# The gated-delta mixer's output stage: middle tiles first, no barrier ahead of it, its rows loaded during the last chunk, and its product in three passes over parts

### Which function is being tuned?

```python
T = D = 1024; heads, head_dim = 8, 128; experts = 16; capacity = 128
for layer in (0, 1):
    hn = rms_norm(x, norm_mix[layer])
    if layer == 0:                                   # gated_deltanet_mixer
        q, k, v, z, gates = projections of hn (convolution, silu on q, k, v; q, k normalized)
        o = scan_forward(q, k, v) + scan_backward(q, k, v)          # [T, 8, 128]
        o = o * rsqrt(mean(o * o, axis=-1) + 1e-6) * norm_w * silu(z)
        mix = o.reshape(T, D) @ w_out                # the stage that the change rewrites
    else:
        mix = conformer_conv_mixer(hn, ...)
    x = x + mix
    x = x + expert_choice_moe(rms_norm(x, norm_ffn[layer]), ...)    # router, top-k, 16 experts
return rms_norm(x, final_norm)
```

### Which lines change?

The barrier after the scan is taken out. `w_out` is loaded into a buffer of its own (`WOR`): its k-tiles 0, 1, 6, 7 from the end of the last step but one and 2 to 5 within the last one. ScalarE rounds each of its eight k-tiles to float32r (`WOH`), GpSimd subtracts four of them to get the rest (`WOL`), VectorE the other four. Tiles are taken in the order 3, 4, 2, 5, 1, 6, 0, 7; the rows of the first two are loaded within the last chunk. The transposed rows are split in the same way into `OTP`, and the product is the sum of high x high, high x low and low x high, each in float32r. The loops over tiles are unrolled. The first half of the router's product now waits for seven tiles of the normed stream in place of four.

```diff
+        WOL, WOH = (below.enter_context(nc.sbuf_tensor(f"out_{n}", [P, KT, D], F32R)) for n in ("low", "high"))
+        below.enter_context(nc.sbuf_tensor("below_out_parts", [P, 108 * K], F32))
+        OTP = below.enter_context(nc.sbuf_tensor("out_stream_parts", [P, 2, 2, KT, P], F32R))
+    with ExitStack() as below:
+        WOR = below.enter_context(nc.sbuf_tensor("out_raw", [P, KT, D], F32))
...
-    wo = tiles(0, KT, D)
-    of, ob, sz, og = (tiles(32 + 8 * i, 2, D) for i in range(4))
-    ot = [tiles(64 + 4 * u, KT, P) for u in range(2)]
-    sqd = part(72, D)
-    nw = part(76, P)
+    of, ob, sz, og = (tiles(64 + 8 * i, 2, D) for i in range(4))
+    sqd = part(188, D)
+    nw = part(192, P)
+    CENTRE_OUT = (3, 4, 2, 5, 1, 6, 0, 7)
+    WO_ORDER = (0, 1, 6, 7, 2, 3, 4, 5)
...
+        def d_load(n):
+            c = CENTRE_OUT[n]
+            if n < 2:
+                sp.wait_ge(o_stored[0], 16 * (c + 1))
+                sp.wait_ge(o_stored[1], 16 * (NT - c))
+                sp.wait_ge(c_dve, DVE_AT["xt5", 1, NT - 1])
+                sp.wait_ge(c_pe, PE_AT["xr", 1, NT - 2])
+            else:
+                sp.wait_ge(d_og, n - 1)
+            for dst, src in ((of, o_dir[0][c]), (ob, o_dir[1][c]),
+                             (sz, nat[c, :, H:2 * H, :].rearrange("p h n -> p (h n)"))):
+                sp.dma_start(dst[:, n % 2, :], src).then_inc(d_loaded[n % 2], 16)
...
+            if i == NT - 1:
+                d_load(0)
+                d_load(1)
+                sp.dma_start(nw, a["dn_norm_w"].partition_broadcast(P)).then_inc(nw_loaded, 16)
+                for d in range(2):
+                    sp.wait_ge(c_pe, PE_AT["ks", d, NT - 1])
+                sp.dma_start(WOR[:, 2:6, :], wo_rows[:, 2:6, :]).then_inc(wo_loaded, 16)
...
-        for d in range(2):
-            sp.wait_ge(c_pe, PE_AT["ks", d, NT - 1])
-            sp.wait_ge(c_pe, PE_AT["kv", d, NT - 2])
-        sp.dma_start(wo, a["dn_w_out"].rearrange("(k p) n -> p k n", p=P)).then_inc(wo_loaded, 16)
+            if i == NT - 2:
+                for d in range(2):
+                    sp.wait_ge(c_pe, PE_AT["p5", d, NT - 1])
+                    sp.wait_ge(c_pe, PE_AT["kv", d, NT - 2])
+                for lo, hi in ((0, 2), (6, 8)):
+                    sp.dma_start(WOR[:, lo:hi, :], wo_rows[:, lo:hi, :]).then_inc(wo_sides, 16)
...
         for d in range(2):
             sp.wait_ge(o_stored[d], 16 * NT)
-        sp.wait_ge(stage_done, 4 * 1)
-        def d_load(c, u):
-            for dst, src in ((of, o_dir[0][ds(c, 1)]), (ob, o_dir[1][ds(c, 1)]),
-                             (sz, nat[ds(c, 1), :, H:2 * H, :].rearrange("o p h n -> o p (h n)"))):
-                sp.dma_start(dst[:, u, :], src.rearrange("o p n -> (o p) n")).then_inc(d_loaded[u], 16)
-        sp.dma_start(nw, a["dn_norm_w"].partition_broadcast(P)).then_inc(nw_loaded, 16)
-        d_load(0, 0)
-        d_load(1, 1)
-        sp.wait_ge(d_loaded[0], 48)
         load_x(sp, a["x"])
         load_gain(sp, 1)
         norm_store_credits(sp)
-        with sp.Fori(1, NT // 2) as it:
-            for u in range(2):
-                c = it * 2 + u
-                sp.wait_ge(d_og, c + 1)
-                d_load(c, u)
+        for n in range(2, NT):
+            d_load(n)
...
+                for t in range(NT):
+                    c = CENTRE_OUT[t]
+                    sp.wait_ge(xs_done, t + 1 + before(n, "xs_done"))
+                    sp.dma_start(hn_d[l][c * P:(c + 1) * P, :], xs[:, t % 2, :]).then_inc(hn_stored[t % 2], 16)
+                    sp.dma_start(acc_d[l][c * P:(c + 1) * P, :], X[:, c, :]).then_inc(acc_stored[l], 16)
+            else:
+                norm_store(sp, n, hn_d[l], acc_d[l], acc_stored[l])
+            if l == 0:
+                sp.wait_ge(d_mm, NT)
...
-        stage_end(pool, 1)
+        for n, k in enumerate(WO_ORDER):
+            if n < 4:
+                pool.wait_ge(d_hi, n + 1)
+                pool.tensor_tensor(WOL[:, k, :], WOR[:, k, :], WOH[:, k, :], ALU.subtract).then_inc(wo_low, 1)
...
-        stage_end(act, 1)
-        act.sem_inc(d_ot, 1)
-        def d_step(c, u, now, prev):
-            if now:
-                act.wait_ge(d_sum, c + 1)
-                act.wait_ge(d_ss, c + 1)
-                act.activation(sqd, of[:, u, :], ACT.Square).then_inc(d_sq, 1)
-                act.wait_ge(d_ss, c + 2)
-                act.activation(ssd[:, u, :], ssd[:, u, :], ACT.Sqrt, scale=1.0 / P, bias=epsb).then_inc(d_rms, 1)
-                act.wait_ge(d_tp, c + 3)
-                act.wait_ge(d_mm, c + 1)
-                act.activation(ot[u], pair(0).rearrange("p (k n) -> p k n", k=KT), ACT.Copy).then_inc(d_ot, 1)
+        act.wait_ge(wo_sides, 32)
+        for d in range(2):
+            act.wait_ge(c_dve, DVE_AT["r", d, NT - 1])
+            act.wait_ge(c_pool, POOL_AT["intra", d, NT - 1])
+        for n, k in enumerate(WO_ORDER):
+            if n == 4:
+                act.wait_ge(wo_loaded, 16)
+            act.activation(WOH[:, k, :], WOR[:, k, :], ACT.Copy).then_inc(d_hi, 1)
+        for d in range(2):
+            act.wait_ge(o_stored[d], 16 * NT)
         act.sem_inc(sq_done, 1)
         act.sem_inc(ht_done, 2)
-        def d_norm(c, u):
-            if earlier(c, NT):
-                d_step(c, u, True, False)
-            if later(c, 2) and earlier(c, NT + 2):
-                act.wait_ge(d_add, c)
-                norm_tile(act, 1, c - 2)
-            if later(c, 4):
-                norm_evac(act, 1, c - 4, 2)
-        for c in range(4):
-            d_norm(c, c % 2)
...
+        def d_square(c, u):
+            act.wait_ge(d_sum, c + 1)
+            if c:
+                act.wait_ge(d_ss, c)
+            act.activation(sqd, of[:, u, :], ACT.Square).then_inc(d_sq, 1)
+        d_square(0, 0)
+        for c in range(NT + 4):
+            u = c % 2
+            if c < NT:
+                act.wait_ge(d_ss, c + 1)
+                act.activation(ssd[:, u, :], ssd[:, u, :], ACT.Sqrt, scale=1.0 / P, bias=epsb).then_inc(d_rms, 1)
+            if c < NT - 1:
+                d_square(c + 1, 1 - u)
+            if c < NT:
+                act.wait_ge(d_tp, c + 1)
+                if c >= 2:
+                    act.wait_ge(d_mm, c - 1)
+                act.activation(OTP[:, u, 0], pair(0).rearrange("p (k n) -> p k n", k=KT), ACT.Copy).then_inc(d_hi, 1)
+            if 2 <= c < NT + 2:
+                act.wait_ge(d_add, c - 1)
+                norm_tile(act, 1, c - 2, CENTRE_OUT[c - 2])
+            if c >= 4:
+                norm_evac(act, 1, c - 4, 2, x=CENTRE_OUT[c - 4])
...
-        stage_end(dve, 1)
-        dve.sem_inc(d_og, 2)
-        dve.sem_inc(d_ss, 1)
...
+        def wo_lows():
+            for n in range(4, KT):
+                dve.wait_ge(d_hi, n + 1)
+                dve.tensor_tensor(WOL[:, WO_ORDER[n], :], WOR[:, WO_ORDER[n], :], WOH[:, WO_ORDER[n], :], ALU.subtract
+                                  ).then_inc(wo_low, 1)
         dve.wait_ge(nw_loaded, 16)
+        def d_rows(c, u):
+            dve.wait_ge(d_sq, c + 1)
+            dve.tensor_reduce(ssd[:, u, :], heads(sqd), AX.X, ALU.add).then_inc(d_ss, 1)
+            dve.wait_ge(d_rms, c + 1)
+            dve.reciprocal(ssd[:, u, :], ssd[:, u, :]).then_inc(d_chain, 1)
+            dve.wait_ge(d_chain, c * 3 + 1)
+            dve.tensor_tensor(heads(of[:, u, :]), heads(of[:, u, :]),
+                              ssd[:, u, :].unsqueeze(2).to_broadcast([P, H, P]), ALU.mult).then_inc(d_chain, 1)
+            dve.wait_ge(d_chain, c * 3 + 2)
+            dve.tensor_tensor(heads(of[:, u, :]), heads(of[:, u, :]),
+                              nw.unsqueeze(1).to_broadcast([P, H, P]), ALU.mult).then_inc(d_chain, 1)
+            dve.wait_ge(d_chain, c * 3 + 3)
+            if c >= 2:
+                dve.wait_ge(d_tp, c - 1)
+            dve.tensor_tensor(og[:, u, :], of[:, u, :], sz[:, u, :], ALU.mult).then_inc(d_og, 1)
+        def d_both(c, u):
+            dve.wait_ge(d_loaded[u], 48 * (c // 2 + 1))
+            dve.tensor_tensor(of[:, u, :], of[:, u, :], ob[:, u, :], ALU.add).then_inc(d_sum, 1)
+        def d_low(c, u):
+            dve.wait_ge(d_hi, KT + c + 1)
+            dve.tensor_tensor(OTP[:, u, 1], pair(0).rearrange("p (k n) -> p k n", k=KT), OTP[:, u, 0], ALU.subtract
+                              ).then_inc(d_ot, 1)
+        def d_stream(p, w):
+            dve.wait_ge(d_mm, p + 1)
+            xt = X[:, CENTRE_OUT[p], :]
+            dve.tensor_tensor(xt, xt, pair(4 + 2 * w), ALU.add).then_inc(d_add, 1)
+        d_both(0, 0)
+        for c in range(NT + 3):
+            u = c % 2
+            if c < NT:
+                d_rows(c, u)
+            if c < NT - 1:
+                d_both(c + 1, 1 - u)
+            if c == 0:
+                wo_lows()
+            if c == 2:
+                dve.wait_ge(gain_loaded, 32)
+                for n in range(2):
+                    dve.wait_ge(s_x[n], 32)
+            if 2 <= c < NT + 2:
```

(157 more changed lines are left out.)

### Where does the old version spend its time?

One profiled execution on the slowest core, in us unless ns is written; L12 is line 12 of the kernel. 1 busy time (PEld: TensorE's weight loads), 2 busy tenths in 40 slices (PEclk: granted clock), 3 DMA queues, 4 the chain that ended last, 5 costly groups with the idle time before them and its releaser, 6 DMA issues.

```text
span 2759.7 us, 32947 instructions
## 1 busy us (share of the span) xinstructions
PE 2432.1 (88%) x11534; PEld 1919.0 (70%) x11534; DVE 1977.6 (72%) x2248; ACT 1582.1 (57%) x1875; POOL 509.8 (18%) x424
## 2 busy tenths in 40 slices
PE   5999999799994955999999968997794699999994
PEld 4777788699992424888888856774341588888883
DVE  4656488667763547999999945999315799999993
ACT  4767523354441233888888844554413488888883
POOL 0133200231210001111111005888000111111100
PEclk8999999799997987999999988998897799999997
DMA  3334322567747364999999950111114599999994
GB/s 114 96 120 132 108 86 82 183 197 222 224 128 274 126 236 162 382 395 395 396 395 396 380 181 25 37 31 70 65 72 175 206 379 397 396 395 397 395 381 157
DMA packets 223135, 620.05 MB, mean 225 GB/s; under 512 B 9792, under 2 KB 80960, under 8 KB 223040
## 3 DMA queue, kind: packets, MB, share of 16 engines
q1 hardware_dynamic: 213824, 585.22, 56.9%
q0 software_dynamic: 9216, 33.56, 4.9%
HBM read 543.11 MB, written 75.63 MB: 224 GB/s over the span
## 4 chain that ended last, share of the span: by engine, by line
PE 75%; DVE 14%; ACT 3%; DMA 3%; issue 2%; POOL 2%; SPq 0%; DVEq 0%; POOLq 0%; ACTq 0%
PE ps L2168 38%; PE ps L256 11%; PE ps L1990 8%; PE ps L2300 4%; PE ps L2108 4%; DVE ps L1793 4%; POOL arena L990 2%; DVE arena L1409 1%; PE ps L2234 1%; PE ps L397 1%; PE ps L1894 1%; PE ps L2158 1%; PE ps L2133 1%; PE ps L2187 1%; DVE idxu L1686 1%
## 5 line engine op out<-in xcount | busy, mean ns | idle before, releaser
L2168 PE MATMUL ps<-expert_high,expert_x_parts 128*128 128x512 f32 x2048 | 567.7, 395 | 15.5 <-DVE expert_x_parts L1724 15.5
L2168 PEld LDWEIGHTS ps<-expert_high,expert_x_parts 128*128 128x128 f32 x2048 | 386.7, 190 | 95.8 <-issue 11.2
L256 PE MATMUL ps<-stream_parts,weight_parts 128*128 128x512 f32 x1536 | 364.7, 395 | 0.1
L1245 ACT ACTIVATE expert_high<-expert_gate 128x1024 fp32r<-128x1024 f32 x272 | 286.2, 1061 | 88.9 <-PE ps L2168 79.7
L1719 DVE TENSOR_TENSOR expert_gate_low<-expert_gate,expert_high 128x1024 fp32r<-128x1024 f32 x272 | 319.6, 1219 | 16.2 <-ACT expert_high L1245 13.2
L256 PEld LDWEIGHTS ps<-stream_parts,weight_parts 128*128 128x128 f32 x1536 | 286.5, 188 | 62.7 <-issue 3.8
L1719 DVE TENSOR_TENSOR expert_up_low<-expert_up,expert_high 128x1024 fp32r<-128x1024 f32 x256 | 295.9, 1219 | 21.7 <-ACT expert_high L1245 21.7
L1990 PE MATMUL ps<-arena 128*128 128x128 f32 (+1 forms) x2464 | 293.5, 283 | 16.6 <-DVE arena L1534 7.7
L1990 PEld LDWEIGHTS ps<-arena 128*128 128x128 f32 x2464 | 289.4, 199 | 20.9 <-DVE arena L1534 9.6
L1245 ACT ACTIVATE expert_high<-expert_up 128x1024 fp32r<-128x1024 f32 x256 | 263.2, 1057 | 52.8 <-PE ps L2168 45.4
L2168 PE MATMUL ps<-expert_high,expert_hidden_parts 128*128 128x512 f32 x1024 | 286.6, 392 | 5.0 <-DVE expert_hidden_parts L1729 5.0
(11 more groups left out here) (229 smaller groups left out, 3411.9 us busy)
## 6 DMA issues: line engine op xcount, KB each, us to landing
expert_gate<-in_w_gate SPq DMA_DIRECT2D x64, 2048.0 KB, 11.5
expert_up<-in_w_up SPq DMA_DIRECT2D x64, 2048.0 KB, 10.3
expert_down<-in_w_down SPq DMA_DIRECT2D x60, 2048.0 KB, 11.2
arena<-nat SPq DMA_DIRECT2D x38, 512.0 KB, 5.8
arena<-in_w_in SPq DMA_DIRECT2D x32, 512.0 KB, 4.8
arena<-qk_t SPq DMA_DIRECT2D x28, 512.0 KB, 7.3
nat<-arena SPq DMA_DIRECT2D x24, 512.0 KB, 3.4
qk_t<-arena SPq DMA_DIRECT2D x16, 512.0 KB, 3.4
```

The costliest lines, as they stand in the source:

```text
L256: last = pe.matmul(out, lhs[:, a_, k, :], rhs(b_, k), start=(k == 0 and n == 0), stop=(k == KT - 1 and n == len(parts) - 1))
L1245: act.activation(HIGH[:, slot_of(kind, e, k), :], RAW[home(kind, e)][:, k, :], ACT.Copy).then_inc(ms["high"], 1)
L2168: last = pe.matmul(ps[:, bank + half_, :], lhs[:, x_, k, :], w_[:, half_ * HALF:(half_ + 1) * HALF], start=(k == 0 and n == 0), stop=(k == ...
```

### How long did it take before?

| | |
|---|---|
| device time, median of 3 | 2759.06 us (2758.97 to 2759.41) |
| profiled execution's own time | 2761.56 us |
| span of the profile | 2759.7 us |
| busy share of TensorE / its weight loads / VectorE / ScalarE / GpSimd | 88% / 70% / 72% / 57% / 18% |
| mean of one pass over 128x1024 float32 in the experts: ScalarE L1245 / VectorE L1719 | 1.061 us / 1.219 us |
| DMA: moved, mean rate | 620.05 MB, 225 GB/s |

### What happened to the run time?

Run time went down by 0.86%.

The changed kernel takes 2734.74 us (median of 4 runs, 2732.78 to 2737.6) against 2759.01 us before (median of 4 here): 24.3 us less, ratio 0.9914, 95% interval 0.9898 to 0.993. The prediction was 2720 us with a range of 2711 to 2731. The direction held; 15 of the forecast 39 us did not come. The profiled execution took 2737.6 us, with a span of 2735.8 us.

A forecast was written before the change was run, and what follows sets the result against it. The prediction took TensorE as the limit of the output-product stage once started, after starving behind the scan. From 2759 us it took 27 for eight faster products and 12 for the earlier start: 2720 us, 2711 to 2731 in 8 of 10 cases.

The forecast's parts named there:

- the forecast 39 us: Whole kernel: 27 us saved by eight output products and 12 us by the earlier start, from 2759 to 2720 us.
- TensorE is the limit once it has started: Output-product stage: TensorE busy without a gap from 867 to 988 us at clock 0.99, 15.5 us a tile.
- VectorE's work per tile fits under a tile's product: Output-product tiles: some 10.5 us of VectorE work fits, with little to spare, under a tile's 12.0 us including transposes.
- the rate of the product: Output product: 48 float32r records at 0.213 us each, about 10.3 us a tile; eight products save 27 us.
- the tail, which was put at no change: Router's end after the last output product: keeps its length, with top-k and experts shifting as a whole.
- the transfers in the last chunk, which were put at no cost: Scan's last chunk: its own loads are in by then, so the new transfers cost nothing.
- one more tile's transposes: Router's end: one more tile's transposes, then two halves of the product, with the length unchanged.
- 855 was forecast: Start of the first output product: at 855 us instead of 867.5.
- the 12 us that the forecast counted: Scan's end to first output product: 12 us gained as the 19.5 us wait gives way to ScalarE's 8.5 us rounding.
- The prediction gave it to rows and weight together: Start after the scan: with rows and w_out already there, the wait of 19.5 us behind the scan goes.
- The one way to less gain that the forecast named: Output-product tiles: less gain if VectorE or the stores of the normed rows pace them; no size or chance given.

### Why was the prediction right in direction and 15 us too low?

**What made the kernel faster.** The output product in three float32r passes takes 10.9 us a tile instead of 13.74. In the kernel before, TensorE was busy without a gap in this stage at clock 0.99, so what the eight products save comes straight off the total: from the first product's start to the last one's end 99.5 us instead of 120.05. With the product alone put back to float32 the kernel took 2757.98 us, ratio to the kernel before 0.9997, so the rest of the change is worth nothing that the time shows. In that run the first product starts 9.3 us sooner after the scan than before, but the products take 1.3 us more and the tail, the stretch from the last output product's end to the end of the router's product, 5.9 us more; 2.2 us remain (176.4 us from the scan's end to the router's end, 178.6 before). The forecast's point that TensorE is the limit once it has started, and that VectorE's work per tile fits under a tile's product, was right: VectorE is busy for 9.9 us of one tile's 12.05 us (the forecast said 10.5, though its eight passes of 1.2 us make 9.6), and TensorE waited for it once, 0.55 us, where VectorE's scaling of a normed tile had waited 4.81 us for a store of normed rows.

Three terms of the forecast's sum failed: the rate of the product, the tail, which was put at no change, and the transfers in the last chunk, which were put at no cost.

**Product too fast in the sum (4.4 us).** The prediction took 0.213 us for a float32r record of 512 columns, from a mean over the experts (60.0 us, 282 records). That mean held 32 transposes of 0.109 us. A run of 72 products alone in the same trace takes 16.34 us, 0.227 us each, and 48 of them 10.9 us, as measured. A tile's product was put at 10.3 us and its saving over eight tiles at 27 us; at 10.92 us it is 8 x 2.82 = 22.6 us, so 4.4 us of the forecast gain did not exist. The order of the operands is not the reason: with the two column halves innermost a tile's product was still 10.94 us. The Trainium skill, "TensorE: Matmul & The Clock Gate", section "Wait — 56ns, not 53.3ns?", states 215.7 ns for back-to-back matmuls of 512 columns at full clock; the float32r records here, with a weight load to each, took 227 ns, and the measurement decides. Whether the weight load is what makes the difference no run here shows. The Trainium skill, "FP8 and Floating Point Precision", section "TensorE Precision Notes", gives true float32 four passes through the array; the trace agrees in size, with 13.74/16 = 0.859 us for one float32 product, 3.8 times 0.227.

**Half clock and one wait (1.9 us).** The first product ran partly at clock 0.50 and took 12.71 us, 1.8 more than a later one; before, the first one took 14.30, 0.56 more than a later one, so 1.2 us net are lost there. The other 0.7 us is TensorE's one wait between products, 0.55 us, with the slower transposes behind it. Neither was in the sum.

**The tail was said to keep its length (5.4 us).** It grew from 19.3 to 24.7 us. The forecast counted "one more tile's transposes" and missed what the diff shows. In the outward order, tiles 0 and 7 come last, so the first half of the router's product, over tiles 0 to 3, can no longer fill the time in which the last norms are made. In both kernels VectorE's program takes the residual sum of the last tile, which waits for the last product, ahead of the scaling of the tile before it, and ScalarE evacuates an earlier norm behind the last tile's square. In the kernel before, this chain ran under the router's first half; now it stands ahead of it. TensorE idles 3.9 us, the granted clock over 958 to 966 us is 0.70, and the router's first half takes 8.52 us instead of 6.97. With tiles in the order 3, 4, 2, 1, 0, 5, 6, 7 and the first half behind the last product and one set of transposes, the tail was 19.3 us again and the kernel took 2729.06 us. The faster products are not the reason: with the product put back to float32 and the outward order kept the tail was 25.2 us.

**New transfers in the last chunk "cost nothing" (2.6 us).** They cost. The weight's 4 MB and both tiles' 3 MB are all issued within the last 18 us of the scan. The middle of the weight landed at 833.7, and ScalarE sat idle for it for 4.64 us; the scan's last output stores took 7.52 us instead of 3.43. ScalarE's square of the first rows, with which their way to the first product begins, stands behind both in its program. The first product started at 858.5, where 855 was forecast; measured from the scan's end, and against the 12 us that the forecast counted, 2.6 us are missing. With the second tile's rows issued behind those stores the first product started 26.0 us after the scan instead of 29.8, at 854.75. Moving the same rows only behind the weight freed the weight but not the stores, and the start gained 1.1 us. One more wait was left and not tried: the first tile's transposed parts and the whole split weight are ready at 851.0, but TensorE's program takes the second tile's transposes (856.6) ahead of the first product, as it did in the kernel before, and TensorE stands idle in between.

**The cause of the earlier start.** The prediction gave it to rows and weight together. With the rows loaded late again, the first product came 31.2 us after the scan instead of 29.8, so the rows' early load is worth 1.4 us; before the change the distance was 39.2. In that run the rows' transfer took 5.27 us instead of 14.66, with two tiles' rows issued together in both kernels. The kernel before issued the weight's 4 MB at 828.8 us, 3.4 us ahead of the rows. So the larger part comes from that weight no longer being in front of them. This is read from the traces: no run moved the weight alone. Nor did a run take out the barrier alone; in the kernel before SyncE issued its next load 0.05 us after the scan's last stores had landed, so no wait for the barrier shows ahead of the rows.

Added up: 39 forecast, minus 4.4 for the rate, 1.9 for clock and wait, 5.4 for the tail and 2.6 for the start (12 forecast, 9.4 measured) gives 24.7; the stretches gave 24.6 and the times 24.3. The one way to less gain that the forecast named, VectorE or the stores of the normed rows pacing the tiles, cost TensorE 0.55 us. The range failed because it allowed for that slower pace and not for a tail in which the order of tiles matters: in the run with the tail back at 19.3 us the kernel took 2729.06 us, inside the range of 2711 to 2731.

### What carries over to other kernels?

Take the rate of an instruction from an unbroken run of that instruction; a count over a window that mixes in short ones gives a rate that none has. When the order of work items changes, look at who consumes them: an order that starts early can leave the consumer without anything to do at the end, and an idle TensorE also pays in clock. Before moving transfers into a stretch, add up its bytes and ask which transfer in it gates the next stage: 1.5 MB that nobody needed yet held up stores and weights by about 4 us.

### What was not expected of the hardware?

Two orders of the same 48 float32r products, with the stationary operand changed at each record or at every second one, ran at the same 10.9 us; the trace has 48 weight loads in either, so a repeated operand was loaded again.

The same first product of 48 records, behind 10.3 us of idle TensorE and one set of transposes, took 11.56, 11.93, 12.56, 12.70, 12.71 and 12.86 us in six executions. The eight transposes behind the 3.9 us gap of the tail took 1.08 us in three executions and 1.95 in three; the granted clock over them was 1.00 where they took 1.08 us and 0.50 where they took 1.95. So the price of the lower clock differs by about 1 us from one execution to the next, and a difference of that size in such a stretch is not to be put down to an edit.

A VectorE addition of 128x1024 float32 that takes 1.22 us elsewhere took 3.35 us at 828.75, beside GpSimd's subtractions of the weight (10.26 us for four); with the second tile's rows loaded behind the scan's last stores, beside the same subtractions, it took 1.22, so this case does not settle what held it.
